# Hybrid attention step: where a forgetting head's turning of the previous head's output stands in the PE queue

## The chip, the cores and the metric

The kernel runs on one core of one Trainium2 chip. The metric is the device time of one execution in microseconds (us). PE is the matrix engine, PEld its weight loads, DVE the vector engine, ACT the scalar engine, POOL the general-purpose engine, SP the queue that issues most of the transfers. Each engine works through its own list of instructions in order and waits for others by semaphores.

## The reference

One encoder step for a prompt of 1024 rows and for 8 running streams of 16 rows with 2048 cached rows each. Of interest here is the prompt's "forgetting" attention, 8 heads of width 64:

```python
def fox_attend(q, k, v, cq, ck, q_pos, k_pos):
    s = jnp.einsum("bqhd,bkhd->bhqk", q, k, preferred_element_type=jnp.float32) * (HEAD_DIM ** -0.5)
    bias = jnp.swapaxes(cq, 1, 2)[:, :, :, None] - jnp.swapaxes(ck, 1, 2)[:, :, None, :]
    mask = k_pos[None, :] <= q_pos[:, None]
    p = jax.nn.softmax(jnp.where(mask, s + bias, -jnp.inf), axis=-1)
    return jnp.einsum("bhqk,bkhd->bqhd", p.astype(v.dtype), v)
```

Eight further heads use stick-breaking attention (sigmoids and running products in place of the softmax). Ahead of both stand an RMS norm and one projection, behind both a norm, a gate, an output projection and a last norm.

## The kernel before

The first 620 us or so are the projection with the running streams' attention laid between its pieces. Then come the 16 prompt heads, one after another: the forgetting heads 0 to 7 (g = 0 in the code), from about 640 to 778 us, then the stick-breaking heads 8 to 15 (g = 1), then the merge.

A head is worked in 8 units u = 0 to 7 of 128 query rows, the longest first: unit u has 8 - u blocks of 128 keys. Every engine walks the same 8 steps of a head, and each step handles several units at different stages. In step u of a forgetting head:

- PE makes the scores of the unit three ahead (L1192, two passes for each 512 columns; unit 7 in step 4, unit 0 of the next head, called n0 below, in step 5, then n1, n2). Then it transposes the probabilities of unit u (L1215) into the banks PTB and PTB + 1 in turn, up to four blocks to a bank; each such group has a number lr (unit 3 has lr 6 and 7, unit 4 has lr 8, unit 5 has lr 9). A group needs the one two numbers back to have been copied out. In even steps it multiplies the last two units with the values (`outputs`, L1239).
- ACT copies the even groups out of their banks (L1423) and makes the exponentials (L1377), DVE copies the odd ones (L1531) and adds the bias and takes the row maxima (`maxima`, L1476 and L1479) of the unit three ahead. The scores of a unit wait for the maxima of the unit two before it, whose bank they take. POOL masks the bias ahead of each maximum (L1663).

The output of a head leaves in two halves. ACT copies four units' sums from the bank PV to oT (`move_o`, L1391), PE turns them back with four transpositions into the bank MI (`turn`, L1254), ACT copies the odd blocks to o_odd (`move_odd`, L1398), and DVE adds and scales (`store_o`: L1500 reciprocal, L1510, L1512) and counts `on_done`. Half 0 of head h is turned in step 6 and stored in step 7, in DVE's list ahead of that step's maxima. Half 1 of head h - 1 is turned in step 4 of head h (h = 1 to 7), and stored by `store_last`. MI is one bank, so the turn of step 6 waits until the half of step 4 is stored:

```python
                elif half or later(h, 1):
                    plain_wait(pe, on_done, 2 * h + half)
```

Constants: `TURN_LAST_AT, MOVE_LAST_AT, TURN_AT, MOVE_AT = 4, 1, 6, 5`; `PREP_AT[0] = {1: 0, 2: 1}` (the next head's keys are turned in steps 1 and 2); `AHEAD = 3`.

Of the kernel before, what the change touches and what calls it, by code (L numbers as in the profile page):

```python
# [47 lines left out]
def build(nc, x_prompt, x_sample, cache_fox_k, cache_fox_v, cache_fox_logf, cache_sb_k, cache_sb_v,  # L48
# [102 lines left out]
    with sems, ExitStack() as keep:  # L151
# [866 lines left out]
        TURN_LAST_AT, MOVE_LAST_AT, TURN_AT, MOVE_AT = 4, 1, 6, 5  # L1018
# [21 lines left out]
        def later(n, least):  # L1040

            return not isinstance(n, int) or n >= least

        def head_of(p, hh):
            return 2 * p + hh

        def unit_of(p, hh, u):
            return 16 * p + 8 * hh + u
# [124 lines left out]
        def pe_prompt(pe):  # L1173
# [83 lines left out]
            def pair(p, g, g_next):  # L1257
                for hh, u, ahead, g_ahead, following in steps(p, g, g_next):
                    h = head_of(p, hh)
                    if ahead:  # L1260
                        scores(*ahead, g_ahead)
                    if following is None and u in (4, 5):
                        b_product(pe, 0, (u - 4,))
                    if g and u == TURN_A_AT:
                        a_turn(pe, h)
                    if g and u == PRODUCT_AT:
                        a_product(pe, h, 0)
                        a_product(pe, h, 1)
                    turning = not g and u == TURN_LAST_AT and later(h, 1)
                    if turning:  # L1270
                        outputs(p, hh, u - 2, g)
                        turn(h - 1, 1)
                    transpose_p(p, hh, u, g)
                    for back in (1,) if turning else (2, 1) if u % 2 == 0 else ():
                        if u:
                            outputs(p, hh, u - back, g)
                        elif hh:
                            outputs(p, 0, NU - back, g)
                        elif later(p, 1):
                            outputs(p - 1, 1, NU - back, int(g and not (isinstance(p, int) and p == NPAIR)))  # L1280
                    if g and u == TURN_LAST_AT:
                        turn(h - 1, 1, last=following is None)
                    if u == TURN_AT:
                        turn(h, 0, last=following is None)
                    if u in PREP_AT[g] and following:
                        if g and PREP_AT[g][u] == 0 and later(h, NHEAD // 2 + 1):
                            pe.wait_ge(pa_moved, 2 * slot_of(h))
                        turn_k_of(pe, *following, PREP_AT[g][u])
                    if u == TURN_S_AT and isinstance(p, int) and p == NPAIR:
                        s_turn(pe, h, hh)  # L1290
                    if following is None and u == 1:
                        b_turn(pe, 0)
                    if following is None and u == 7:
                        b_turn(pe, 1)
# [75 lines left out]
        def act_prompt(act):  # L1370
            def softmax(p, hh, u):
                k, h, n = unit_of(p, hh, u), head_of(p, hh), (TP - u) * P
                if u % 4 == 0 and later(h, 2):
                    act.wait_ge(rinv_done, 2 * (h - 2) + u // 4 + 1)
                act.wait_ge(negmax_ready, k + 1)
                x = pr[:, u % 4, 0:n]
                act.activation(x, x, ACT.Exp, bias=negmax[:, u % 4:u % 4 + 1], scale=SCALE,  # L1377
                               accum_out=rowsum[:, TP - 1 - u, hh:hh + 1]).then_inc(pf_ready, 1)

            def sigmoids(p, hh, u):  # L1380
                k, n = unit_of(p, hh, u), (TP - u) * P
                wait_unit_free(act, p, hh, u)
                act.wait_ge(sc_ready, k + 1)
                act.activation(om[:, u % 4, 0:n], sc_view(u, n), ACT.Sigmoid, scale=-SCALE).then_inc(sig_step, 1)  # L1384
                act.activation(pr[:, u % 4, 0:n], sc_view(u, n), ACT.Sigmoid, scale=SCALE).then_inc(s_moved, 1)

            def move_o(h, half):
                act.wait_ge(pv_done, NU * h + 4 * half + 4)
                if later(h, 1):
                    act.wait_ge(otr_ready, 2 * h - 1 + half)  # L1390
                act.activation(oT[:, half], bank[:, PV, :], ACT.Copy).then_inc(ot_moved, 1)  # L1391

            def move_odd(h, half):
                act.wait_ge(otr_ready, 2 * h + half + 1)
                if half or later(h, 1):
                    act.wait_ge(on_done, 2 * h + half)
                odd = bank[:, MI, :].rearrange("p (t a d) -> p t a d", t=4, a=2)[:, :, 1]
                act.activation(o_odd[:], odd, ACT.Copy).then_inc(odd_moved, 1)  # L1398

            def pair(p, g, g_next):  # L1400
                for hh, u, ahead, g_ahead, following in steps(p, g, g_next):
                    h = head_of(p, hh)
                    if g and u == TURN_A_AT:
                        a_high(act, h)
                    if g and u == 0 and later(h, NHEAD // 2 + 1):
                        a_move(act, h - 1, 0)
                        a_move(act, h - 1, 1)
                    if u == TURN_S_AT + 1 and isinstance(p, int) and p == NPAIR:
                        s_move(act, hh)
                    if u == 5 and isinstance(h, int) and h >= NHEAD - 2:  # L1410
                        b_gate(act, h - (NHEAD - 2))
                    if g and u == TURN_LAST_AT + 1:
                        move_odd(h - 1, 1)
                    if u == TURN_AT + 1:
                        move_odd(h, 0)
                    if u - 1 in PREP_AT[g] and following:
                        split_k(act, *following, PREP_AT[g][u - 1])
                    if u == MOVE_AT:
                        move_o(h, 0)
                    if not g:  # L1420
                        for n in range(TRB[u]):
                            if (TRA[u] + n) % 2 == 0:
                                act.activation(*move_pt(act, p, hh, u, n, g), ACT.Copy).then_inc(pt_moved_act, 1)  # L1423
                            if u == MOVE_LAST_AT and n == 0 and later(h, 1):
                                move_o(h - 1, 1)
                    else:
                        if u == MOVE_LAST_AT and later(h, 1):
                            move_o(h - 1, 1)
                        if act_turns(TRA[u]):
                            for n in range(TRB[u]):  # L1430
                                act.activation(*move_pt(act, p, hh, u, n, g), ACT.Copy).then_inc(pt_moved_act, 1)

                    if (g_next if hh == 1 and u + AHEAD - 1 >= NU else g) == 0:
                        softmax(*ahead_of(p, hh, u, AHEAD - 1))
                    if not g and u == TURN_LAST_AT and later(h, 1):
                        move_odd(h - 1, 1)
                    if ahead and g_ahead:
                        sigmoids(*ahead)
                    if isinstance(p, int) and p == NPAIR - 1 and hh == 0:
                        round_wo(act, u)  # L1440
                    if u == GATE_A_AT and following and (g or isinstance(h, int) and h == NHEAD // 2 - 1):
                        a_square(act, h + 1)
                        a_gate(act, h + 1)
                    if u == 2 and following is None:
                        b_high(act, 0)

            def start():
                for u in range(AHEAD - 1):
                    softmax(0, 0, u)

            run_pairs(act, start, pair)
            b_gate(act, 2)
            b_gate(act, 3)
            a_move(act, NHEAD - 1, 0)
            a_move(act, NHEAD - 1, 1)
            b_high(act, 1)
            move_o(NHEAD - 1, 1)
            b_high(act, 2)
            act_merge_first(act)
            move_odd(NHEAD - 1, 1)  # L1460

        def dve_prompt(dve):
# [57 lines left out]
            def pair(p, g, g_next):  # L1520
                for hh, u, ahead, g_ahead, following in steps(p, g, g_next):
                    h = head_of(p, hh)
# [14 lines left out]
                        b_low(dve, 0)  # L1537
                    if ahead:
                        (scans if g_ahead else maxima)(*ahead)
                    if not g and u == TURN_LAST_AT:  # L1540
                        store_last(p, hh, g)
                    if u == NU - 1 and isinstance(h, int) and h == NHEAD - 2:
                        b_silu(dve, 0)
# [93 lines left out]
        def slot_of(h):  # L1637
            return h - NHEAD // 2
# [549 lines left out]
```

## Time and profile before

| | |
|---|---|
| median of 3 runs | 1037.45 us (1035.69 to 1038.99) |
| the profiled execution | 1039.62 us, span 1037.9 us |
| mean granted clock of PE | 0.995 |
| busy share of the span | PE 96%, PEld 83%, DVE 64%, ACT 45%, POOL 27% |
| chain that ended last | PE 78%, DVE 7%, POOL 6%, issue 4%, ACT 3% |

The time of the profiled execution is its span and 1.7 us around it. "L1192" is line 1192 of the kernel. The timelines merge like instructions that follow each other: the first number is the start, the second the time from the first start to the last end, the count stands behind an x, and a bracket names idle time ahead of the first and what ended it. Matmuls overlap, so the next group starts before the last one's end. A row by windows gives a stretch and its length, the busy us (and instructions) of PE, PEld, DVE, ACT and POOL, then PE's granted clock, the share of the transfer engines and GB/s. One call of `outputs` shows two matmuls for each block.

### The profile page before, as it was taken

The page shows a single profiled execution, that of the slowest core. Times are in us where ns is not written, and L with a number is a line of the kernel's source. Part 1 is how long each engine was busy: PE and PEld are TensorE (multiplying, and loading weights), DVE is VectorE, ACT ScalarE, POOL GpSimd, SP SyncE. Part 2 cuts the span into 40 slices and gives each one's busy share as a digit, 9 for nine tenths or more (in the row PEclk, how much of TensorE's full clock was granted, in tenths as well). Part 3 has the DMA queues.
Part 4 walks back from the last instruction along what each step waited for, and adds up shares of the span by engine and source line. Part 5 has one row for each costly group of instructions (what it writes and reads, how often), then busy time and mean ns, then how long its engine had stood idle before and what let it go on. Part 6 is the DMA issues. An engine that isn't in the chain of part 4 may idle for free.

```text
span 1037.9 us, 27298 instructions
## 1 busy us (share of the span) xinstructions
PE 993.2 (96%) x11204; PEld 857.3 (83%) x11204; DVE 663.0 (64%) x982; ACT 462.0 (45%) x912; POOL 282.6 (27%) x293
## 2 busy tenths in 40 slices
PE   5899999999999999999999998999998999998997
PEld 5898789887789888898888997887776888887786
DVE  4648365645675646675556723787769877887387
ACT  5522213221132232232322323676788778877353
POOL 2300000000000010111201110531286666665497
PEclk9999999999999999999999999999999999999999
DMA  6367698698999888779978777756444242421443
GB/s 232 115 244 264 197 334 343 252 356 315 343 343 333 350 318 320 283 304 350 356 298 306 279 232 237 199 130 165 109 112 102 62 102 71 103 69 44 142 164 141
DMA packets 121474, 234.02 MB, mean 225 GB/s; under 512 B 60553, under 2 KB 91273, under 8 KB 103953
## 3 DMA queue, kind: packets, MB, share of 16 engines
q1 hardware_dynamic: 96016, 209.33, 58.4%
q10 hardware_dynamic: 25344, 23.08, 6.5%
q8 instruction: 84, 1.38, 0.5%
q14 instruction: 30, 0.24, 0.1%
HBM read 204.52 MB, written 27.86 MB: 224 GB/s over the span
## 4 chain that ended last, share of the span: by engine, by line
PE 78%; DVE 7%; POOL 6%; issue 4%; ACT 3%; DMA 1%; DVEq 0%; ACTq 0%; POOLq 0%; SPq 0%
PE bank L881 30%; PE bank L868 9%; PE bank L945 7%; PE bank L988 6%; PE bank L1732 6%; PE bank L1239 5%; PE bank L1215 4%; PE bank L1192 4%; PE bank L973 3%; DVE pr L1476 2%; PE bank L1170 1%; PE bank L1254 1%; DVE om L1487 1%; POOL o_nat L1907 1%; POOL m_stat L1894 1%
## 5 line engine op out<-in xcount | busy, mean ns | idle before, releaser
L881 PE MATMUL bank<-w_hi,hT_hi 128*128 128x256 f32 (+1 forms) x896 | 260.1, 290 | 4.0 <-DVE hT_lo L615 3.3
L881 PE MATMUL bank<-w_hi,hT_lo 128*128 128x256 f32 (+1 forms) x896 | 253.6, 283 | 0.8 <-issue 0.8
L881 PE MATMUL bank<-w_lo,hT_hi 128*128 128x256 f32 (+1 forms) x896 | 253.7, 283 | 0.0
L881 PEld LDWEIGHTS bank<-w_hi,hT_hi 128*128 128x128 f32 x896 | 171.2, 191 | 9.0 <-DVE hT_lo L615 5.3
L881 PEld LDWEIGHTS bank<-w_hi,hT_lo 128*128 128x128 f32 x896 | 171.2, 191 | 1.0 <-issue 1.0
L881 PEld LDWEIGHTS bank<-w_lo,hT_hi 128*128 128x128 f32 x896 | 171.4, 191 | 0.1
L531 ACT ACTIVATE u_out<-bank 128x256 f32<-128x256 f32 x112 | 42.9, 383 | 264.9 <-PE bank L881 264.6
L725 DVE STREAM_TRANSPOSE k_buf<-k_buf 128x2048 f32<-128x2048 f32 x64 | 146.1, 2297 | 13.1 <-DMA k_buf<-in_cache_fox_k 7.8
L1597 POOL TENSOR_TENSOR pr<-pr,om 128x1023 f32<-128x1023 f32 (+3 forms) x64 | 94.5, 1484 | 66.8 <-DVE om L1487 50.5
L1215 PE MATMUL bank<-ident,pr 128*128 128x128 f32 x576 | 87.3, 280 | 5.1 <-POOL pr L1597 2.5
L1239 PE MATMUL bank<-pT,v_nat 128*64 128x128 f32 x1152 | 85.5, 280 | 0.7 <-ACT oT L1391 0.7
L1192 PE MATMUL bank<-k_hl,q_hh 128*128 128x512 f32 x192 | 77.0, 401 | 9.2 <-DVE rowmax L1476 5.7
L742 DVE TENSOR_TENSOR_SCAN d_om<-d_om 128x2064 f32<-128x2064 f32 x8 | 35.7, 4458 | 70.0 <-ACT d_om L562 70.0
L1215 PEld LDWEIGHTS bank<-ident,pr 128*128 128x128 f32 x576 | 67.7, 143 | 13.4 <-POOL pr L1597 3.0
L1239 PEld LDWEIGHTS bank<-pT,v_nat 128*64 128x64 f32 x1152 | 68.2, 137 | 12.0 <-issue 10.4
L1487 DVE TENSOR_TENSOR_SCAN om<-om 128x1024 f32<-128x1024 f32 (+3 forms) x32 | 71.7, 2246 | 8.5 <-ACT om L1384 8.5
L839 POOL TENSOR_TENSOR d_pn<-d_pn,d_om 128x15 f32<-128x15 f32 x8 | 3.7, 460 | 262.5 <-DVE d_om L742 235.8
L945 PE MATMUL bank<-k_buf,q_cur 32*32 32x512 f32 x2048 | 72.3, 598 | 0.0
L1192 PE MATMUL bank<-k_hl,q_ll 128*128 128x512 f32 x192 | 64.6, 349 | 0.0
L832 POOL CAST pick_cur<-pickf 128x128 fp32r<-128x128 bf16 x8 | 2.3, 293 | 222.5 <-PE bank L958 222.5
L988 PE MATMUL bank<-v_ring,d_pT 128*32 128x128 f32 x2048 | 59.2, 273 | 0.0
L988 PEld LDWEIGHTS bank<-v_ring,d_pT 128*32 128x32 f32 x2048 | 54.9, 110 | 3.0 <-issue 1.4
(217 smaller groups left out, 1948.1 us busy)
## 6 DMA issues: line engine op xcount, KB each, us to landing
k_buf<-in_cache_fox_k SPq DMA_DIRECT2D x32, 1024.0 KB, 9.8
v_ring<-in_cache_fox_v SPq DMA_DIRECT2D x32, 1024.0 KB, 9.2
k_buf<-in_cache_sb_k SPq DMA_DIRECT2D x32, 1024.0 KB, 10.3
v_ring<-in_cache_sb_v SPq DMA_DIRECT2D x32, 1024.0 KB, 8.7
w_raw<-in_w_in SPq DMA_DIRECT2D x14, 1024.0 KB, 8.6
out<-u_out ACTq DMA_DIRECT2D x72, 128.0 KB, 5.9
q_scratch<-u_out ACTq DMA_DIRECT2D x64, 128.0 KB, 7.1
k_nat<-out SPq DMA_DIRECT2D x32, 256.0 KB, 4.2
```

Source lines behind the costliest of these rows:

```text
L531: act.activation(u_out[:, r % UO, :], bank[:, U + i % 2, 0:NCOL], ACT.Copy).then_inc(u_moved, 1)
L725: dve.transpose(chunk, chunk).then_inc(kx_done, 1)
L868: mm = pe.matmul(bank[:, b, :], a[c % 2][:, k, cols], h[:, k, toks], start=(k == 0 and n == 0), stop=(k == KD - 1 and n == 2))
L881: mm = pe.matmul(bank[:, U + i % 2, w_cols(c)], a[:, k, hcols(s)], b[c % 2][:, k, w_cols(c)], start=(k == 0 and n == 0), stop=(k == KD - 1 ...
L945: mm = pe.matmul(bank[32 * j:32 * j + 32, DSC + r, :], q_t[rows_r, half, h, :], k_buf[rows_r, :, at:at + 32], start=(g == 1 and hh == 0 an ...
L988: mm = pe.matmul(bank[2 * DS * j:2 * DS * j + 2 * DS, MIX, 0:P], d_pT[:, 4 * c + t, 2 * DS * j:2 * DS * j + 2 * DS], v_ring[:, q % NV, t, ...
L1192: mm = pe.matmul(out, a[:, hh, i * P:i * P + P], k_hl[:, hh, seg * 512:seg * 512 + w], start=(a is q_hh), stop=(a is q_ll and not diagonal ...
L1215: mm = pe.transpose(bank[:, turn_at(u, lr, g), (j % 4) * P:(j % 4) * P + P], pr[:, u % 4, j * P:j * P + P], ident[:])
L1239: mm = pe.matmul(bank[part, PV, (i % 4) * P:(i % 4) * P + P], v_nat[:, j, hh * HD:hh * HD + HD], turned_p(hh, lr)[:, (j % 4) * P:(j % 4) * ...
L1487: dve.tensor_tensor_scan(x, x, x, 1.0, ALU.mult, ALU.bypass).then_inc(scan_done, 1)
L1597: pool.tensor_tensor(x, x, om[:, u % 4, 1:n], ALU.mult).then_inc(pb_ready, 1)
L1732: mm = pe.matmul(out, a[:, k, :], b[:, first + k, cols], start=(k == 0 and n == 0), stop=(k == NPAIR - 1 and n == 2))
```

## The change

For the forgetting heads 1 to 7, step 4 and step 5:

- PE, step 4. Before: scores of unit 7; values of unit 2; turn of half 1 of the previous head; transpositions of unit 4; values of unit 3. After: scores of unit 7; transpositions of unit 4; values of units 2 and 3; turn.
- ACT. `move_odd` of that half goes from the end of step 4, behind the exponentials of unit 6, to the head of step 5, ahead of `move_o` of half 0. Between the two places stands only, in head 6, one rounding of output weights (L1684), which now goes ahead of it.
- DVE. `store_last` goes from step 4, behind the maxima of unit 7, to step 5, behind the copy of lr 9 and the maxima of n0 (in head 7, behind the scan of n0).

No instruction is added or removed, and no transfer. The stick-breaking heads keep their order.

```diff
@@ -1266,19 +1266,15 @@
                     if g and u == PRODUCT_AT:
                         a_product(pe, h, 0)
                         a_product(pe, h, 1)
-                    turning = not g and u == TURN_LAST_AT and later(h, 1)
-                    if turning:
-                        outputs(p, hh, u - 2, g)
-                        turn(h - 1, 1)
                     transpose_p(p, hh, u, g)
-                    for back in (1,) if turning else (2, 1) if u % 2 == 0 else ():
+                    for back in (2, 1) if u % 2 == 0 else ():
                         if u:
                             outputs(p, hh, u - back, g)
                         elif hh:
                             outputs(p, 0, NU - back, g)
                         elif later(p, 1):
                             outputs(p - 1, 1, NU - back, int(g and not (isinstance(p, int) and p == NPAIR)))
-                    if g and u == TURN_LAST_AT:
+                    if u == TURN_LAST_AT and (g or later(h, 1)):
                         turn(h - 1, 1, last=following is None)
                     if u == TURN_AT:
                         turn(h, 0, last=following is None)
@@ -1409,7 +1405,7 @@
                         s_move(act, hh)
                     if u == 5 and isinstance(h, int) and h >= NHEAD - 2:
                         b_gate(act, h - (NHEAD - 2))
-                    if g and u == TURN_LAST_AT + 1:
+                    if u == TURN_LAST_AT + 1 and (g or later(h, 1)):
                         move_odd(h - 1, 1)
                     if u == TURN_AT + 1:
                         move_odd(h, 0)
@@ -1432,8 +1428,6 @@
 
                     if (g_next if hh == 1 and u + AHEAD - 1 >= NU else g) == 0:
                         softmax(*ahead_of(p, hh, u, AHEAD - 1))
-                    if not g and u == TURN_LAST_AT and later(h, 1):
-                        move_odd(h - 1, 1)
                     if ahead and g_ahead:
                         sigmoids(*ahead)
                     if isinstance(p, int) and p == NPAIR - 1 and hh == 0:
@@ -1537,7 +1531,7 @@
                         b_low(dve, 0)
                     if ahead:
                         (scans if g_ahead else maxima)(*ahead)
-                    if not g and u == TURN_LAST_AT:
+                    if not g and u == TURN_LAST_AT + 1:
                         store_last(p, hh, g)
                     if u == NU - 1 and isinstance(h, int) and h == NHEAD - 2:
                         b_silu(dve, 0)
```

## Rows read from the trace of the kernel before

**Rows 1.** By windows: head 3's stretch, and the start of head 8

```profile
692.00:708.60 16.60, 16.23 (x150) 13.64 (x150) 12.90 (x38) 12.22 (x28) 2.29 (x8) 1.00 0.46 132
784.50:789.50 5.00, 5.00 (x30) 4.20 (x31) 4.80 (x3) 4.70 (x10) 3.31 (x2) 0.66 0.38 88
```

**Rows 2.** Waits of 660 to 780 us: total us, times, longest us

```profile
DVE o_nat L1510 <- ACT o_odd L1398: 7.1, 8, 1.2
...
PE bank L1192 <- DVE rowmax L1476: 4.2, 10, 1.5
```

**Rows 3.** Timeline of PE, head 3: start us, us, instruction, count, [idle before]

```profile
700.42 0.31 PE L1192 MATMUL bank<-k_hl,q_hh 128*128 128x128 f32 x1
...
700.76 0.88 PE L1239 MATMUL bank<-pT,v_nat 128*64 128x128 f32 x12
701.57 0.66 PE L1254 MATMUL bank<-ident,oT 128*128 128x128 f32 x4
...
702.60 0.87 PE L1239 MATMUL bank<-pT,v_nat 128*64 128x128 f32 x10
703.39 0.50 PE L1192 MATMUL bank<-k_hl,q_hh 128*128 128x512 f32 x1
...
704.42 0.49 PE L1215 MATMUL bank<-ident,pr 128*128 128x128 f32 x3
...
706.89 0.65 PE L1254 MATMUL bank<-ident,oT 128*128 128x128 f32 x4
707.30 0.48 PE L1192 MATMUL bank<-k_hl,q_hh 128*128 128x512 f32 x1
...
708.64 0.50 PE L1192 MATMUL bank<-k_hl,q_hh 128*128 128x512 f32 x1 [0.28 <-DVE rowmax L1476]
```

**Rows 4.** Timeline of PE, head 0, step 4, whose order has no turn

```profile
650.53 0.31 PE L1192 MATMUL bank<-k_hl,q_hh 128*128 128x128 f32 x1
...
651.45 0.63 PE L1215 MATMUL bank<-ident,pr 128*128 128x128 f32 x4 [0.49 <-ACT pT L1423]
652.00 1.52 PE L1239 MATMUL bank<-pT,v_nat 128*64 128x128 f32 x22
653.46 0.50 PE L1192 MATMUL bank<-k_hl,q_hh 128*128 128x512 f32 x1
```

**Rows 5.** Timeline of ACT, head 3, steps 3 and 4

```profile
700.67 0.60 ACT L1423 ACTIVATE pT<-bank 128x512 f32<-128x512 f32 x1 [0.16 <-PE bank L1215]
...
703.77 0.37 ACT L1398 ACTIVATE o_odd<-bank 128x256 f32<-128x256 f32 x1
```

**Rows 6.** Timeline of DVE, head 3, steps 4 to 7

```profile
704.85 0.42 DVE L1512 TENSOR_TENSOR o_nat<-o_nat,rowinv 128x256 f32 x1
705.19 0.55 DVE L1531 COPY pT<-bank 128x384 f32<-128x384 f32 x1
705.66 1.22 DVE L1476 CUSTOM_DVE_ANT_0 pr<-bank,c_b 128x1024 f32<-128x1024 f32 x1
...
706.92 0.15 DVE L1479 TENSOR_SCALAR negmax<-rowmax 128x1 f32<-128x1 f32 x1
707.49 1.09 DVE L1476 CUSTOM_DVE_ANT_0 pr<-bank,c_b 128x896 f32<-128x896 f32 x1 [0.42 <-POOL c_b L1663]
...
709.34 0.18 DVE L1500 RECIPROCAL rowinv<-rowsum 128x4 f32<-128x4 f32 x1 [0.23 <-issue]
709.67 0.42 DVE L1510 TENSOR_TENSOR o_nat<-bank,o_odd 128x256 f32 x1
```

**Rows 7.** Timeline of PE, end of head 6 and first step after head 7

```profile
765.39 0.50 PE L1192 MATMUL bank<-k_hl,q_hh 128*128 128x512 f32 x1 [1.53 <-DVE rowmax L1476]
...
784.45 1.09 PE L1215 MATMUL bank<-ident,pr 128*128 128x128 f32 x8 [2.24 <-POOL pr L1597]
```

**Rows 8.** Timeline of DVE, head 7, steps 5 to 7

```profile
778.40 4.21 DVE L1487 TENSOR_TENSOR_SCAN om<-om 128x1024 f32<-128x1024 f32 x2 [1.70 <-ACT om L1384]
...
783.37 1.31 DVE L1512 TENSOR_TENSOR o_nat<-o_nat,rowinv 128x256 f32<-128x256 f32 x1
```

## The prediction

> **What bounds the kernel now.** I read the windows first: over head 3 PE is busy 16.23 of 16.60 us at the full granted clock, DVE 12.90, ACT 12.22, POOL 2.29 [rows 1]. So PE sets the pace here, and a stop of PE is paid in full. Then the waits: between 660 and 780 us PE stood 4.2 us in ten waits for DVE's row maxima, and DVE stood 7.1 us for ACT's copy of the odd blocks [rows 2]. The second is the store of the previous head's half, which DVE now holds open while the turned sums are on their way. Last the timelines of PE, ACT and DVE over head 3, and that of PE over head 0: head 0 has no previous head, so its step 4 already runs in the order of the new kernel, without the turn.
>
> **Part 1: PE's step 4.** Before, from the scores of unit 7 to the first scores of n0: 703.39 - 700.42 = 2.97 us, turn and both halves of the values included [rows 3]. In the new order the transpositions of unit 4 (lr 8) stand straight behind two short score passes. They need the bank that ACT empties of lr 6, and that copy runs in head 3 from 700.67 to 701.27 [rows 5]. Before, values of unit 2 (from 700.76) and turn (from 701.57) covered it [rows 3]; now nothing does. Head 0 shows the price: transpositions at 651.45, 0.92 after the scores, 0.49 of it waiting for ACT's copy; then the burst of 22 from 652.00; n0 at 653.46 [rows 4]. That is 2.93 us without the turn. A turn takes 707.30 - 706.89 = 0.41 ahead of scores [rows 3]. New step: 2.93 + 0.41 = 3.34, so **+0.37 us per head**. The gain of the single burst is in this sum: without the 0.49 the new order would take 2.85, only 0.12 less than now. So the burst itself is worth about a tenth of a microsecond per head. Bounds of this part: -0.12 and +0.37; I take the upper, since head 0 measured it in place.
>
> **Part 2: the store behind the maxima of n0.** Before, DVE's last operation of the store starts at 704.85 and ends at 705.27 [rows 6], and PE comes to the turn of step 6 at 706.89 [rows 3]: 1.6 us to spare. After, counted from the start t of PE's transpositions of unit 5 (704.42 in head 3 before, 0.49 long [rows 3]):
>
> - DVE's copy of lr 9 can start at t + 0.5, since the store is no longer ahead of it (before at 705.19, t + 0.77).
> - From the start of that copy to the end of n0's negated maximum is 706.92 + 0.15 - 705.19 = 1.88 [rows 6]: t + 2.38.
> - Reciprocal to addition 709.67 - 709.34 = 0.33; addition to scaling 0.45 (the addition takes 0.42); scaling 0.42 [rows 6]: 1.20 in all, t + 3.6.
> - PE is ready for the turn of step 6 at t + 706.89 - 704.42 = t + 2.47 [rows 3]. It must wait until `on_done` counts the store, because both turns use the bank MI. Wait: **1.1 us per head**, 1.0 if the reciprocal is seen sooner, 1.2 with a semaphore's delay.
>
> Behind that wait in PE's list stand the scores of n2 and everything after; who waits for those are DVE's maxima and ACT's exponentials, which move with PE. ACT's odd copy is not late: it follows a turn that ends 2 us before DVE wants it. In head 6 it has the rounding ahead of it as well, which the same 2 us hold.
>
> What is given back: the store gets rid of DVE's wait of 7.1 us in all [rows 2], and n1's maximum no longer waits 0.42 for POOL's mask (made during the store). n1's maximum starts at about t + 3.5 (before 707.49, t + 3.07 [rows 6]) and ends by t + 4.6; PE, itself 1.1 later, asks for it at t + 2.47 + 1.1 + (708.64 - 706.89 - 0.28) = t + 5.0. So PE's waits for row maxima vanish. They are 4.2 us in ten, 1.53 of it at 765.39 [rows 2, 7]; the other nine are 2.7 us over heads 1 to 6, **-0.45 us per head**. Bounds: nothing given back but the 0.28 of head 3's row, or all.
>
> **Sum for heads 1 to 5:** 0.37 + 1.10 - 0.45 = 1.02 each, 5.1 us. **Head 6:** there the wait of 1.53 is set by the chain from DVE's n1 maximum through the next store to n2's, so PE shifts as that chain does: 0.37 + 3.5 - 3.07 = 0.8 us; POOL works beside it and can lengthen the store to about 1.7.
>
> **Head 7:** DVE's step 5 holds a scan, not a maximum. The two scans run from 778.40 without a gap, 2.1 us each [rows 8]; the store of 1.2 us now comes between them. The scaling beside POOL's products took 1.31 at 783.37, against 0.42 for the addition ([rows 8], [rows 6]), so it may be 2.1. The Trainium skill (GPSIMD Engine Reference, Specifications) says that GpSimd shares its SBUF interfaces with VectorE and contends with VectorE instructions that have two SBUF inputs; the scaling is one, and the trace agrees with its 1.31. The second scan, POOL's second product, and the rest of this chain (scan, product, transposition; PE waits 2.24 at its head [rows 7]) come later by 0.37 plus 1.2 to 2.1. PE's own longer wait for the store lies inside its waits there. I take **+1.8 us**.
>
> **Total:** 5.1 + 0.8 + 1.8 = 7.7 us. Heads 8 to 15 keep their code, and with PE busy over 96% of the span I count on no slack there. The profiled execution took 1039.62 us (span 1037.9 and 1.7 around it), 2.2 above the median of the runs; its new time is 1047.3. Against the median 1037.45 that makes **1045.1 us**, 0.74% slower.
>
> **Rivals.**
>
> 1. *Both waits are hidden.* The store ends before PE reaches the turn, as it would if DVE began the copy of lr 9 more than a microsecond earlier. Then per head +0.37 in step 4 and -0.28 at head 3's wait: +0.6 over seven heads, 1038. Against it: PE's own transpositions gate that copy, and the sum from there is 3.6 against 2.47. Chance 0.09.
> 2. *The burst wins* (the other side). It decides if ACT's copy of lr 6 ends before PE has made unit 7's scores, and the store before the turn: -0.12 and -0.45 per head, seven times, -4.0 us: 1033.5. For it: a tenth per switch is real, and the 7.1 us of DVE go away. Against it: rows 4 show the copy late in this very order. Chance 0.05.
> 3. *PE's clock falls with the new stops.* Over 784.5 to 789.5, right behind a stop of 2.24 us [rows 7], the granted clock is 0.66 [rows 1], so some 3.4 of 5 us ran at 1.2 GHz in place of 2.4 and cost 1.7 us. If each of heads 1 to 6 fell so, the time would be 1045.1 + 6 x 1.7 = 1055. Against it: the wait of 1.53 at 765.39 is followed by a pass of 0.50, as long as that at 708.64 at the full clock ([rows 7], [rows 3]); the new stops are 0.5 and 1.1. The Trainium skill (TensorE: Matmul & The Clock Gate, Part 1) calls the half clock the default that activity releases, which speaks for this rival; the trace agrees with that at 784.5 and not at 765.39. Chance 0.06.
> 4. *The main case*: both new waits of PE, clock unchanged. Chance 0.80.
>
> **How the numbers follow.** Low end of the main case: step 4 at +0.2, a wait of 0.9 and the whole 0.45 back is 0.65 a head, 3.3 for five, plus 0.3 and 0.8: +4.4, less a run's spread: 1041. High end: 0.37 + 1.2 - 0.28 = 1.29 a head, 6.5, plus 1.7 and 2.5: +10.7, 1048 to 1049. The range 1041 to 1049 leaves out rivals 1 to 3, 2 in 10 together. This measurement tells a change from none at about 0.3%, 3.1 us: 1034.3 to 1040.6. Faster: rival 2, 0.05. Same: rival 1 and a little of the main case's tail, 0.11. Slower: 0.84.
>
> **What the profile of the changed kernel would show.** Part 1: in heads 1 to 7 a wait of about 0.5 for ACT's copy (L1423) ahead of the transpositions of unit 4, then 22 matmuls of values, the turn, the scores of n0, 3.3 us from the scores of unit 7. Part 2: a wait of about 1.1 ahead of the turn of step 6 with DVE's scaling (L1512) as its releaser; hardly any waits for row maxima between 660 and 780; DVE's wait for the odd copy gone; the second scan near head 7 with the store ahead of it. Head 3 to head 4 grows by about 1.0 us. The prediction is wrong if the turn of step 6 starts without a wait, if DVE's list takes less than 2.5 us from PE's transpositions to the store, or if waits that I count as lost time take the place of others beyond those named, in heads 4 to 7 above all.

## The result and the profile after

The changed kernel takes 1046.8 us (median of 6 runs, 1045.61 to 1047.54) against 1037.09 us before (6 runs). The ratio is 1.0087, 95% interval 1.0074 to 1.0099: 9.0 us slower by the ratio, 9.7 between the medians. Forecast were 1045.1 us, +7.7, in a range of 1041 to 1049.

In each of heads 1 to 7 PE has a new wait ahead of unit 4's transpositions (bank lines "L1215") and one ahead of the turn of step 6 ("L1254"). The waits of 656 to 782 us in the changed kernel (total us, times, longest) answer to [rows 2]; lines of the code have moved by up to six:

```profile
DVE pT L1525 <- PE bank L1215: 17.6, 13, 2.3
...
PE bank L1254 <- issue: 8.5, 6, 1.7
...
PE bank L1215 <- ACT pT L1419: 4.2, 8, 0.9
...
PE bank L1192 <- DVE rowmax L1470: 2.3, 6, 0.7
```

Of the eight waits for ACT's copies (4.2 us) seven are for lr 6, one in each of heads 1 to 7; the eighth, 0.43 us, was there before. The waits ahead of the turn are 8.5 us in six, heads 1 to 6. The profile puts these down to "issue", because an empty instruction stands between the wait for `on_done` and the first transposition; who is waited for has to be read from the code and from DVE's timeline. DVE's wait for the odd copy is gone, and in its place DVE waits 17.6 us for PE's transpositions.

PE's timeline of head 3 answers to [rows 3] and [rows 4]:

```profile
701.46 0.31 PE L1192 MATMUL bank<-k_hl,q_hh 128*128 128x128 f32 x1
...
702.36 0.66 PE L1215 MATMUL bank<-ident,pr 128*128 128x128 f32 x4 [0.48 <-ACT pT L1419]
702.95 1.52 PE L1239 MATMUL bank<-pT,v_nat 128*64 128x128 f32 x22
704.40 0.66 PE L1254 MATMUL bank<-ident,oT 128*128 128x128 f32 x4
704.82 0.48 PE L1192 MATMUL bank<-k_hl,q_hh 128*128 128x512 f32 x1
...
705.83 0.49 PE L1215 MATMUL bank<-ident,pr 128*128 128x128 f32 x3
...
709.58 0.63 PE L1254 MATMUL bank<-ident,oT 128*128 128x128 f32 x4 [1.21 <-issue]
...
710.75 0.27 PE L1215 MATMUL bank<-ident,pr 128*128 128x128 f32 x1
710.78 0.48 PE L1192 MATMUL bank<-k_hl,q_hh 128*128 128x512 f32 x1
...
713.81 0.50 PE L1192 MATMUL bank<-k_hl,q_hh 128*128 128x512 f32 x1 [0.66 <-DVE rowmax L1470]
```

From unit 7's scores to those of n0 it is now 704.82 - 701.46 = 3.36 us (2.97 before, 3.34 forecast). The turn of step 6 comes 3.75 us after the start t of unit 5's transpositions (2.47 before, 3.6 forecast). DVE over the same head, as in [rows 6]:

```profile
706.46 0.56 DVE L1525 COPY pT<-bank 128x384 f32<-128x384 f32 x1 [2.29 <-PE bank L1215]
706.93 1.22 DVE L1470 CUSTOM_DVE_ANT_0 pr<-bank,c_b 128x1024 f32<-128x1024 f32 x1
...
708.19 0.15 DVE L1473 TENSOR_SCALAR negmax<-rowmax 128x1 f32<-128x1 f32 x1
708.27 0.18 DVE L1494 RECIPROCAL rowinv<-rowsum 128x4 f32<-128x4 f32 x1
708.59 0.42 DVE L1504 TENSOR_TENSOR o_nat<-bank,o_odd 128x256 f32 x1
709.05 0.42 DVE L1506 TENSOR_TENSOR o_nat<-o_nat,rowinv 128x256 f32 x1
709.39 1.08 DVE L1470 CUSTOM_DVE_ANT_0 pr<-bank,c_b 128x896 f32<-128x896 f32 x1
```

Between the negated maximum of n0 and the maximum of n1, where DVE had stood 0.42 us idle, now stands the store, and PE starts its turn 0.11 us after the scaling ends at 709.05 + 0.42 = 709.47.

Where the 9 us lie can be read from the start of unit 7's scores in each head (PE's timelines, us):

| interval | before | after | difference |
|---|---|---|---|
| head 1 to head 6 | 85.75 | 92.77 | +7.02 |
| head 6 to head 7 | 18.77 | 18.94 | +0.17 |
| head 7 to head 8 | 23.11 | 24.72 | +1.61 |
| head 8 to head 9 | 23.51 | 23.74 | +0.23 |
| head 9 to head 14 | 113.83 | 113.83 | 0 |

The sum is 9.03. The spans differ by less, 1045.0 - 1037.9 = 7.1, because head 1 was reached 1.9 us sooner in the profiled execution of after (665.07 against 667.00), through code that is the same; of two single executions only the stretches are comparable. Past head 9 nothing is absorbed. The wait of 4.95 us in head 7, with the scaling of the store at 1.80 us (0.42 in head 3), PE, then DVE, then POOL:

```profile
788.78 1.09 PE L1254 MATMUL bank<-ident,oT 128*128 128x128 f32 x4 [4.95 <-issue]
789.52 0.78 PE L1192 MATMUL bank<-k_hl,q_hh 128*128 128x512 f32 x1
```

```profile
784.02 2.29 DVE L1481 TENSOR_TENSOR_SCAN om<-om 128x1024 f32<-128x1024 f32 x1 [1.73 <-ACT om L1380]
...
786.88 1.80 DVE L1506 TENSOR_TENSOR o_nat<-o_nat,rowinv 128x256 f32<-128x256 f32 x1
788.60 2.01 DVE L1481 TENSOR_TENSOR_SCAN om<-om 128x896 f32<-128x896 f32 x1
```

```profile
786.40 2.00 POOL L1591 TENSOR_TENSOR pr<-pr,om 128x1023 f32<-128x1023 f32 x1 [4.39 <-DVE om L1481]
```

POOL's product runs from 786.40 to 788.40, and the scaling that began beside it ends at 788.68; the addition just ahead of it (786.42) took 0.42 beside the same product.

### The profile page after: what moved, and what is told of

Read it like the earlier page. It is cut to its first block, busy times and chain, and to the rows that moved or that the text cites. A ratio compares the mean times of both kernels' runs of the same rounds, so it can differ in the third digit from the quotient of the medians.

```text
span 1045.0 us, 27298 instructions
## 1 busy us (share of the span) xinstructions
PE 990.8 (95%) x11204; PEld 855.8 (82%) x11204; DVE 661.7 (63%) x982; ACT 463.7 (44%) x912; POOL 278.5 (27%) x293
## 3 DMA queue, kind: packets, MB, share of 16 engines
q8 instruction: 84, 1.38, 0.5%
## 4 chain that ended last, share of the span: by engine, by line
PE 81%; DVE 5%; POOL 5%; issue 5%; ACT 3%; DMA 1%; ACTq 0%; DVEq 0%; POOLq 0%; SPq 0%
PE bank L881 29%; PE bank L868 9%; PE bank L945 7%; PE bank L1239 6%; PE bank L988 6%; PE bank L1726 5%; PE bank L1192 5%; PE bank L1215 5%; PE bank L973 3%; PE bank L1254 2%; PE bank L1170 1%; DVE pr L1470 1%; POOL o_nat L1901 1%; POOL m_stat L1888 1%; POOL zb L1811 1%
## 5 line engine op out<-in xcount | busy, mean ns | idle before, releaser
L1591 POOL TENSOR_TENSOR pr<-pr,om 128x1023 f32<-128x1023 f32 (+3 forms) x64 | 90.9, 1426 | 72.4 <-DVE om L1481 55.1
L1215 PE MATMUL bank<-ident,pr 128*128 128x128 f32 x576 | 86.8, 278 | 6.4 <-ACT pT L1419 4.7
L1215 PEld LDWEIGHTS bank<-ident,pr 128*128 128x128 f32 x576 | 66.8, 143 | 15.3 <-issue 5.2
```

The lines of the kernel that those rows point to most:

```text
L1215: mm = pe.transpose(bank[:, turn_at(u, lr, g), (j % 4) * P:(j % 4) * P + P], pr[:, u % 4, j * P:j * P + P], ident[:])
L1591: pool.tensor_tensor(x, x, om[:, u % 4, 1:n], ALU.mult).then_inc(pb_ready, 1)
```

## The experiments

For each, the step of a head is given as the interval of the scores of unit 7 from head 1 to head 5, divided by 4: 16.90 us before, 18.33 after. It is read from one profiled execution of each kernel.

**The order on PE alone** (`e1`): the changed kernel with ACT and DVE as before.

```diff
-                    if u == TURN_LAST_AT + 1 and (g or later(h, 1)):
+                    if g and u == TURN_LAST_AT + 1:
                         move_odd(h - 1, 1)
...
                         softmax(*ahead_of(p, hh, u, AHEAD - 1))
+                    if not g and u == TURN_LAST_AT and later(h, 1):
+                        move_odd(h - 1, 1)
...
-                    if not g and u == TURN_LAST_AT + 1:
+                    if not g and u == TURN_LAST_AT:
                         store_last(p, hh, g)
```

> The changed order of PE's step 4 (transpositions of unit 4, one burst of values, turn last) with the store of the half back in step 4 on DVE and its odd copy back at the end of ACT's step 4. Theory (two separate waits, of which the one for the store at the turn of step 6 is the larger): the store ends before PE comes to that turn, so only the wait of 0.5 for ACT's copy of lr 6 stays, +0.1 to +0.37 us a head: 1038 to 1040. Rival A (the order on PE carries the loss, the place of the store is secondary): 1044 or more. Rival B (the waits are not additive, either alone costs nearly all): 1044 or more here and in the run with the store's place alone.

Measured: 1039.49 us against 1037.44, ratio 1.0020 (1.0008 to 1.0033), step 17.25 us (+0.35). Waits, same columns:

```profile
DVE o_nat L1506 <- ACT o_odd L1394: 9.6, 8, 1.5
...
PE bank L1215 <- ACT pT L1419: 4.2, 8, 0.9
...
PE bank L1192 <- DVE rowmax L1472: 3.6, 9, 1.5
```

There is no wait at the turn, and the time is inside the 1038 to 1040 that were expected. The wait for ACT's copy is the same 4.2 us as in the changed kernel.

**The place of the store alone** (`e2`): the kernel before with ACT's and DVE's edits only.

```diff
-                    if g and u == TURN_LAST_AT + 1:
+                    if u == TURN_LAST_AT + 1 and (g or later(h, 1)):
                         move_odd(h - 1, 1)
...
-                    if not g and u == TURN_LAST_AT and later(h, 1):
-                        move_odd(h - 1, 1)
...
-                    if not g and u == TURN_LAST_AT:
+                    if not g and u == TURN_LAST_AT + 1:
                         store_last(p, hh, g)
```

> The reverse: PE's step 4 in the order of before, the store in step 5 behind the maxima of n0, the odd copy at the head of ACT's step 5. Theory: the wait of 1.1 to 1.4 ahead of the turn of step 6 is there in full, DVE's waits for the odd copy are gone, no wait of 0.5 ahead of unit 4: +1.0 us a head and +1.4 in head 7, 1043.5 to 1045.5. Rival A: 1037 to 1039. Rival B: 1044 or more, as the other run.

Measured: 1044.69 us, ratio 1.0071 (1.0049 to 1.0093), step 17.99 us (+1.09):

```profile
PE bank L1254 <- issue: 9.0, 7, 2.0
...
PE bank L1192 <- DVE rowmax L1474: 2.3, 6, 0.7
...
PE bank L1215 <- ACT pT L1423: 0.4, 1, 0.4
```

The two parts add up: 0.35 + 1.09 = 1.44 us a head, and the whole change is 18.33 - 16.90 = 1.43. Rivals A and B fall. The store's place is about three quarters of the loss per head.

**Cover for the copy of lr 6** (`e3`), on the changed kernel:

```diff
+                    covered = not g and u == TURN_LAST_AT and later(h, 1)
+                    if covered:
+                        outputs(p, hh, u - 2, g)
                     transpose_p(p, hh, u, g)
-                    for back in (2, 1) if u % 2 == 0 else ():
+                    for back in (1,) if covered else (2, 1) if u % 2 == 0 else ():
```

> The changed kernel, but the values of unit 2 go ahead of the transpositions of unit 4 again; turn still last, store in step 5. Theory: ACT's copy of lr 6 is covered by 0.8 us of matmuls, the wait of 0.48 goes, one switch between kinds of matmul (0.1) comes back: 0.37 us a head less than the changed kernel, 1044.0 to 1044.8. Rival (the wait at the turn only takes over the 0.37, since the later chain sets the pace): 1046.5.

Measured: 1044.21 us, ratio 1.0067 (1.0046 to 1.0088), step 17.94 us: 0.39 less than the changed kernel. The wait of 0.48 and the tenth that a second burst costs both come out as expected. Only from head 6 to head 7 is this execution longer than the changed kernel's, 19.89 us against 18.94. There PE stops for 2.28 us ahead of the turn at 764.24, and right behind that its granted clock is 0.50, the lower level (1.2 GHz), for 3.2 us:

```profile
764.80:768.00 3.20, 3.20 (x13) 2.81 (x13) 1.92 (x8) 2.43 (x4) 2.03 (x3) 0.50 0.02 5
```


**The turn last, nothing else** (`e10`): the kernel of `e1` with the same cover, so that against the kernel before, which the diff is taken from, only the turn has moved.

```diff
-                    turning = not g and u == TURN_LAST_AT and later(h, 1)
-                    if turning:
-                        outputs(p, hh, u - 2, g)
-                        turn(h - 1, 1)
+                    covered = not g and u == TURN_LAST_AT and later(h, 1)
+                    if covered:
+                        outputs(p, hh, u - 2, g)
...
-                    if g and u == TURN_LAST_AT:
+                    if u == TURN_LAST_AT and (g or later(h, 1)):
                         turn(h - 1, 1, last=following is None)
```

> The kernel before, but with the turn of the previous head's half behind the values of unit 3, at the end of PE's step 4; no burst, no uncovered copy (values of unit 2 stay ahead of the transpositions of unit 4), store in step 4. It tells what the late turn costs by itself, through DVE's store held open longer. Theory: the store ends about 1.1 us later than before, at about the time when PE's transpositions of unit 5 allow the copy of lr 9: 0 to 0.1 a head, 1037 to 1038. Rival (the 0.35 a head of the order alone came of the late turn, not of ACT's copy of lr 6): 1039 to 1040.

Measured: 1036.59 us against 1037.1, ratio 0.9990 (0.9978 to 1.0003), step 16.85 us; 1037 to 1038 were expected. A late turn costs nothing by itself:

```profile
DVE o_nat L1509 <- ACT o_odd L1397: 6.8, 8, 1.1
...
PE bank L1192 <- DVE rowmax L1475: 4.2, 10, 1.5
```

So the 0.35 us of `e1` are ACT's copy and not the turn's place.

**The store ahead of the maxima of n0** (`e5`), on the changed kernel:

```diff
+                    if not g and u == TURN_LAST_AT + 1:
+                        store_last(p, hh, g)
                     if ahead:
                         (scans if g_ahead else maxima)(*ahead)
-                    if not g and u == TURN_LAST_AT + 1:
-                        store_last(p, hh, g)
```

> The changed kernel with DVE's store of the half in step 5 ahead of the maxima of n0 (in head 7 ahead of the scan), behind the copy of lr 9. Theory (DVE's chain from PE's unit 5 to n1's maximum holds 1.2 us of store wherever it stands in it): the wait of 1.2 to 1.5 at the turn goes, but n1's maximum comes no sooner, so PE waits about 1.1 a head at the scores of n3 instead; only head 7's share (about 1.4, store no longer between the scans) comes back: 1044.5 to 1046. Rival (only the wait for on_done at the turn costs, the chain has slack): 1039 to 1040, as the run with the order of PE alone.

Measured: 1045.24 us against 1038.34, ratio 1.0064 (1.0040 to 1.0088), step 18.31 us. PE's timeline of head 3, from the turn of step 6:

```profile
707.46 0.66 PE L1254 MATMUL bank<-ident,oT 128*128 128x128 f32 x4
708.59 0.50 PE L1192 MATMUL bank<-k_hl,q_hh 128*128 128x512 f32 x1 [0.47 <-DVE rowmax L1470]
...
710.30 0.50 PE L1192 MATMUL bank<-k_hl,q_hh 128*128 128x512 f32 x1 [0.63 <-DVE rowmax L1470]
```

The turn follows at once, but PE now waits at the scores of n2 and of n3, and the waits for row maxima are 8.6 us in 17. The step is the same 18.3 us. It isn't the wait for `on_done` that costs, then, but 1.2 us of store in DVE's list between PE's unit 5 and the maximum of n1, wherever they stand in it. What came back lies in head 7, whose scans stand together again: head 7 to head 8 takes 23.47 us, 1.25 less than in the changed kernel. Head 6 gives 0.84 of it away (19.78 us to head 7 against 18.94), as its old wait of 1.53 at n4 is back.

**Head 7's share** (`e6`): the changed kernel with head 7's store in step 4.

```diff
-                    if not g and u == TURN_LAST_AT + 1:
+                    if not g and u == TURN_LAST_AT + (not (isinstance(h, int) and h == NHEAD // 2 - 1)):
```

> The changed kernel, but in head 7 alone DVE stores the half in step 4 again, so that nothing stands between its two scans. Theory: of head 7's 1.6 us all but the 0.37 of step 4 comes back: 1045.4 to 1045.8. Rival (head 7's chain has slack for a store): no difference to the changed kernel, 1046.8.

Measured: 1046.25 us against 1038.34, ratio 1.0075 (1.0054 to 1.0095). The intervals overlap with that of the changed kernel, so the ratio doesn't decide alone; in the timelines, head 7 to head 8 takes 23.48 us (24.72 after, 23.11 before). 1.24 us come back, and the 0.37 of step 4 stays. The median lies above the 1045.4 to 1045.8 expected, so this result rests on the timelines of one execution each.

**A smaller store** (`e9`): on the changed kernel, the store of half 1 leaves out the scaling.

```diff
+                    if half:
+                        dve.tensor_tensor(dst, even, o_odd[:], ALU.add).then_inc(on_done, 1)
+                    else:
...
```

> The changed kernel with a smaller dose of the suspected work: the store of half 1 of each forgetting head leaves out its scaling by the reciprocal of the row sums (so that half of the output is not the reference's); addition and reciprocal stay. DVE has 0.46 us less between n0's and n1's maxima, and the turn of step 6 may start that much sooner. Theory (the turn waits for the end of DVE's chain): 0.46 a head in heads 1 to 6 and as much or more in head 7, where POOL's work stretches it: 1043.0 to 1044.0. Rival (n3's and n4's maxima take over at once): 1046 or more.

Measured: 1042.37 us against 1037.1, ratio 1.0044 (1.0031 to 1.0057), step 17.72 us, 0.61 less than the changed kernel. The turn of step 6 in head 3 waits 0.74 us in place of 1.21:

```profile
711.03 0.63 PE L1254 MATMUL bank<-ident,oT 128*128 128x128 f32 x4 [0.74 <-issue]
```

From head 2 to head 5 the steps fall by 0.46, 0.54 and 0.47, from head 1 to head 2 by 0.99. The second number is larger because in head 1 of the changed kernel the scaling stood beside an instruction of POOL and took 0.96 us (672.41 to 673.37), where it takes 0.42 in heads 2 to 5: without it, DVE is done 1.00 us sooner in head 1 and 0.46 in the others. So in heads 1 to 5 the wait goes with the length of DVE's list. Head 6 is otherwise: its turn comes 1.22 us sooner, but its wait at n4 grows from 0.26 to 1.23, since the scaling of half 0 now falls beside POOL and takes 1.38 us in place of 0.54, and from head 6 to head 7 only 0.23 us come back. The median is 0.6 below the lower end of what was expected, 1043.0 to 1044.0.

**Three tries to shorten PE's waits in the kernel before.** They ask whether what I counted as given back can be had at all. First the odd copy earlier on ACT (`e4`):

```diff
+                    if not g and u == TURN_LAST_AT and later(h, 1):
+                        move_odd(h - 1, 1)
                     if u == MOVE_AT:
                         move_o(h, 0)
```

> The kernel before, with one edit: ACT makes the odd copy of the half ahead of its copy of lr 8 and the exponentials of unit 6 in step 4. Theory (DVE's held-open store delays the chain copy of lr 9, maxima of n0, n1 by 0.2 to 0.3, and PE waits for those): DVE's waits of 7.1 us for the odd copy shrink below 1, PE's waits for row maxima by 0.2 to 0.4 a head: 1034.5 to 1036. Rival (PE's waits are set by other things): 1037.

Measured: 1036.82 against 1037.44, ratio 0.9997 (0.9985 to 1.0010), step 16.79 us (-0.11):

```profile
PE bank L1192 <- DVE rowmax L1476: 3.4, 8, 1.6
...
DVE o_nat L1510 <- ACT o_odd L1398: 0.7, 1, 0.7
```

DVE's open wait of 7.1 us [rows 2] shrinks to 0.7, and PE's waits for row maxima only from 4.2 to 3.4. The expected 1034.5 to 1036 is missed: the step says a tenth of a microsecond a head, and the time can't tell that from nothing.

Then the store of half 0 behind the maxima of n2 (`e7`), and both (`e8`):

```diff
+                    held = not g and not (isinstance(h, int) and h == NHEAD // 2 - 1)
-                    if u == (TURN_AT if g else TURN_AT + 1):
+                    if u == (TURN_AT if g else TURN_AT + 1) and not held:
                         store_o(p, hh, 0, g)
...
                         (scans if g_ahead else maxima)(*ahead)
+                    if u == TURN_AT + 1 and held:
+                        store_o(p, hh, 0, g)
```

> The kernel before, with one edit: DVE's store of half 0 in step 7 goes behind the maxima of n2 (heads 0 to 6). Theory (PE's waits for row maxima at the scores of n4 come of the copy of lr 11 and this store ahead of n2's maximum): these waits vanish, 0.2 to 0.4 a head and 1.0 or more of head 6's 1.53, total -2 to -3 us: 1034.5 to 1035.5. Rival: the waits move on to the scores of units 5 or 6, 1037.

> The same edit and the early odd copy of step 4 together, on the kernel before. Theory: the waits at n3 (0.28, of which the early odd copy takes half) and at n4 both nearly gone, -2.5 to -4 us: 1033.5 to 1035. Rival: 1037.

Measured: `e7` 1038.3 against 1038.34, ratio 0.9998 (0.9984 to 1.0013); `e8` 1036.8, ratio 0.9989 (0.9976 to 1.0002). Both are above what was expected (1034.5 to 1035.5 and 1033.5 to 1035). In `e7` the scores of n4 in head 3 start without a wait (0.43 before), and the wait shows up one group later, at the second bank of unit 1's transpositions, for DVE's copy, where it grows from 0.22 to 0.72:

```profile
712.61 0.50 PE L1192 MATMUL bank<-k_hl,q_hh 128*128 128x512 f32 x1
...
714.50 0.55 PE L1215 MATMUL bank<-ident,pr 128*128 128x128 f32 x3 [0.72 <-DVE pT L1531]
```

The profiled execution of `e7`, 1042.4 us, is the slowest of its twelve. In it the granted clock is 0.57 over 768 to 772, and head 6 to head 7 takes 20.52 us against 18.77 before, so its head 6 tells nothing of the edit.

Last, the maxima of n0 ahead of the copy of lr 9, on top of `e4` (`e11`):

```diff
+                    early = not g and u == 5 and not g_ahead
+                    if early:
+                        maxima(*ahead)
                     for n in range(TRB[u]):
...
-                    if ahead:
+                    if ahead and not early:
                         (scans if g_ahead else maxima)(*ahead)
```

> The kernel before with two edits: the early odd copy of step 4, and in DVE's step 5 the maxima of n0 ahead of the copy of lr 9 (not in head 7). The scores of n0 end before the transpositions of unit 5, and the copy then fills the 0.42 in which DVE waits for POOL's mask. Theory (PE's waits at the scores of n3 and n4 in the kernel before are the end of this DVE chain): n1's maximum comes about 0.7 sooner, the waits at n3 and most of those at n4 go, a wait of up to 0.3 for the copy of lr 9 may come ahead of the values of unit 5: -0.1 to -0.4 a head, 1034.5 to 1036.5. Rival (the waits move on to that copy in full): 1037.

Measured: 1038.18 against 1037.05, ratio 1.0016 (1.0004 to 1.0029), slightly slower, where 1034.5 to 1036.5 was expected. Both new places of the wait in head 3:

```profile
704.92 0.65 PE L1239 MATMUL bank<-pT,v_nat 128*64 128x128 f32 x6 [0.27 <-DVE pT L1534]
...
709.76 0.50 PE L1192 MATMUL bank<-k_hl,q_hh 128*128 128x512 f32 x1 [0.67 <-DVE rowmax L1476]
```

The wait at n3 is gone, 0.27 stands ahead of the values of unit 5 and 0.67 (0.43 before) at n4. No version beats the kernel before beyond its interval.

## Why the prediction was right or wrong

**Part 1, the uncovered copy of lr 6: right.** 0.37 a head forecast from head 0; 0.39 in head 3 (3.36 against 2.97), 0.35 with the order alone, 0.39 from the cover; 0.38 is the mean of heads 1 to 5. The burst's own gain is about the tenth that the sum held.

The means of heads 1 to 5 for the pieces of a head, in us, from PE's timelines:

| piece | before | after | difference | forecast |
|---|---|---|---|---|
| scores of unit 7 to n0 | 2.97 | 3.35 | +0.38 | +0.37 |
| n0 to the turn of step 6 | 3.50 | 4.90 | +1.39 | +1.10 |
| that turn to n3 | 1.70 | 1.20 | -0.50 | -0.45 for both |
| n3 to n4 | 2.62 | 2.75 | +0.14 | |
| whole head | | | +1.40 | +1.02 |

**Part 2, the wait at the turn: right in kind, mis-sized.** I took the wait as 1.1 us; the turn comes 1.39 later. Heads 1 to 5 take 5.06, 4.95, 4.76, 4.95 and 4.77 us from n0 to the turn. In head 3 DVE's own operations were as long as forecast. What was missing there are the handovers: DVE's copy of lr 9 starts 0.14 us after the transpositions' end (705.83 + 0.49 to 706.46), and PE starts 0.11 after the scaling's end. The sum had 0.01 for the first and up to 0.1 for the second only in its bound. The other heads add what head 3 doesn't have: in heads 2 and 4 the reciprocal starts 0.25 us after the negated maximum does and not 0.08, and in head 1 the scaling takes 0.96.

**What is given back: the step that was wrong in its reasoning.** The text said that PE's waits for row maxima vanish, -0.45 us a head. It showed this for the wait at n3 only, and then booked all nine waits besides the one of 1.53. Of these nine five stand at n3 (1.59 us), three at n4 (0.86), and one, 0.22 at 661.05, is in head 0, which the change doesn't touch. The waits fell from 4.2 in ten to 2.3 in six: none is left at n3, and in heads 2 to 5 the one at n4 is new or longer. n3 to n4 takes 713.81 - 710.78 = 3.03 us in head 3, 2.84 before. There DVE's list holds the copy of lr 11, which has to wait for PE's transposition of unit 7, then the store of half 0, then n2's maximum; a PE that comes to n3 sooner waits the more at n4. `e7` and `e11` show the same in head 3: take the wait away at one place and it is back at the next. In `e4` about a tenth was kept.

That -0.45 came near the measured -0.50 + 0.14 = -0.36 all the same is luck, and has a second cause. At n3 before, the profile shows 0.28 us idle [rows 3], but the wait cost 0.55: from turn to n3 it was 1.75 us, and without a wait it is 710.78 - 709.58 = 1.20. A pass that doesn't wait starts 0.03 after the single transposition ahead of it (710.75), long before that one ends; idle time counts only from its end. So more came back at n3 than the idle time promised, and a part of it was lost at n4.

**Heads 1 to 5** were therefore 7.0 us and not 5.1. **Head 6** cost 0.17, not 0.8: its new wait at the turn is the longest of the six, 1.74, but its 1.53 at n4 [rows 7] is down to 0.26. The chain from n1's to n2's maximum, which I held to be fixed, got shorter: DVE no longer waits there for the odd copy, and the scaling beside POOL took 0.54 us in place of 1.38. DVE, head 6, step 7, after:

```profile
769.19 0.54 DVE L1506 TENSOR_TENSOR o_nat<-o_nat,rowinv 128x256 f32<-128x256 f32 x1
```

**Head 7** cost 1.61, and 0.23 more up to head 9, for 1.8 forecast.

**The total.** It lay in the range partly by luck: heads 1 to 5 were 1.9 us above the forecast and head 6 was 0.6 below it. Of the signs named ahead, head 3 to head 4 grew by 18.76 - 17.47 = 1.29 us and not about 1.0, and the waits for row maxima did not all but vanish.

**Rivals.** The hidden waits (1) and the winning burst (2) are out: `e1` and `e2` each are slower than before with an interval above 1. The falling clock (3) didn't come in heads 1 to 6 of the profiled execution: through stops of 1.2 to 1.7 us the granted clock is 1.00.

```profile
665.00:777.00 112.00, 96.65 (x905) 82.14 (x903) 79.65 (x229) 81.94 (x178) 41.55 (x72) 1.00 0.52 123
```

As a mechanism it is real, though. In `e3` the stop of 2.28 us in head 6 was followed by 3.2 us at the lower level, and head 6 to head 7 became about 1 us longer. The length of a stop alone doesn't decide: `e5` has one of 2.24 us in head 7, as long as the one before [rows 7], and its clock is 1.00 over 784 to 800; in head 6 of `e7` the fall came with no stop above 0.94 us ahead of it. Whether unprofiled runs of the changed kernel had such a fall in heads 1 to 6 can't be read.

Behind the 4.95 us of head 7 the granted clock is 0.63 over 6.3 us (before 0.66 over 5 [rows 1]):

```profile
788.70:795.00 6.30, 6.22 (x33) 5.36 (x34) 4.81 (x6) 3.92 (x8) 2.20 (x2) 0.63 0.02 4
```

That makes 4.7 us at 1.2 GHz against 3.4 before. The Trainium skill (TensorE: Matmul & The Clock Gate, Part 1) calls the half clock the default that activity releases; the long stop agrees with it, the short ones left the clock alone. A fall of this kind need not cost anything there: `e6` has 3.4 us of it between 790 and 795, `e5` none, and both take the same time from head 7 to head 8, 23.48 and 23.47 us. What the longer fall of the changed kernel costs no run separates from the store between the scans.

## What to carry to other kernels

Before moving work on an engine that is far from busy, find the chain that runs through it between two points of the engine that is busy: here 1.2 us of DVE work cost little where it stood before (to take its open wait away won 0.11 us a head in `e4`), and over a microsecond a head inside the chain, whatever its order there. A wait that a reorder removes is given back in full only if the next wait of the same engine isn't fed by the same chain; count the next one before booking the gain. And a copy that is hidden by accident, as ACT's of lr 6 by the values of unit 2, should be named before the cover is moved.

## What the runs showed of the hardware

Idle time of PE in the profile understates what a wait costs by the overlap of the matmuls: 0.28 us shown, 0.55 us lost. A handover took 0.14 us from PE's last matmul to DVE's start and 0.11 from DVE's end to PE's start. DVE's scaling of 128x256, which reads two tensors in SBUF, took 0.42 us alone. Where a TENSOR_TENSOR of POOL was running at its start and lengthened it, it ended 0.28 or 0.29 us behind POOL's end, however long that took:

| kernel, head | POOL ends | scaling ends | scaling, us |
|---|---|---|---|
| before, 7 | 784.40 | 784.68 | 1.31 |
| after, 1 | 673.09 | 673.37 | 0.96 |
| after, 6 | 766.45 | 766.74 | 1.18 |
| after, 7 | 788.40 | 788.68 | 1.80 |
| `e9`, 6 | 769.56 | 769.85 | 1.38 |

So when a store meets POOL decides its price, and a move of the store changes that too. The addition ahead of it, which reads one of its two tensors from a bank, took 0.42 us also beside POOL.
